# Channel-major decay logs, queries and keys of linear attention in a decoder layer, with a scan for the cumulative decay

### What does this kernel compute?

```python
log_a = log_sigmoid(lra @ gla_w_lr + gla_b_lr) / 16          # per token and key channel
gcum = cumsum(log_a over the tokens of a chunk)
g_mid = gcum at the middle of the chunk;  g_last = gcum at its end
q_mid = q * exp(gcum - g_mid);  k_mid = k * exp(g_mid - gcum)
a_intra = causal(q_mid @ k_mid.T)
o = a_intra @ v + (q * exp(gcum)) @ state
state = state * exp(g_last) + (k * exp(g_last - gcum)).T @ v
```

### Which lines change?

The decay logits are computed with the channel on the partition (four fp32 products per block in place of one), and so are queries and keys (64 products with 128 moving columns in place of 16 with 512). ScalarE writes a `Relu` of the negated logits in addition. A VectorE scan along the tokens sums both terms of the logs; its one chain runs through all four heads. GpSimd subtracts the middle column of each head and makes the three small per-channel columns. ScalarE's two exponentials read that difference from on-chip memory. The unit `D` is gone on PE and VectorE, and only the keys are transposed, back to token-major, for the state update.

```diff
-PE_STEP = [("kqT", "t", 0), ("lra", "s", 0), ("sc", "t", 0), ("wo", "w", 0), ("kv", "s", 0), ("A", "t", 0), ("wo", "w", 1), ("U", "t", 0), ("sc", "t", 1),
-           ("v", "s", 0), ("z", "s", 0), ("v", "s", 1), ("sc", "t", 2), ("o", "t", 0), ("qb", "s", 0), ("qb", "s", 1), ("pt", "t", 0), ("D", "s", 0),
+PE_STEP = [("kmT", "t", 0), ("lra", "s", 0), ("sc", "t", 0), ("wo", "w", 0), ("kv", "s", 0), ("A", "t", 0), ("wo", "w", 1), ("U", "t", 0), ("sc", "t", 1),
+           ("v", "s", 0), ("z", "s", 0), ("v", "s", 1), ("sc", "t", 2), ("o", "t", 0), ("qb", "s", 0), ("qb", "s", 1), ("pt", "t", 0),
            ("sc", "t", 3), ("q", "s", 0), ("k", "s", 0), ("pv", "t", 0), ("r", "s", 0), ("pt", "t", 1), ("r", "s", 1), ("pv", "t", 1), ("swaT", "s", 0),
            ("ga", "s", 0), ("ga", "s", 1), ("xT", "n", 0), ("gb", "s", 0), ("y", "t", 0), ("gb", "s", 1)]
-ACT_STEP = [("kqT", "t", 0), ("lra", "s", 0), ("sc", "t", 0), ("kv", "s", 0), ("v", "s", 0), ("sc", "t", 1), ("z", "s", 0), ("v", "s", 1), ("ln1", "w", 0),
-            ("sc", "t", 2), ("qb", "s", 0), ("qb", "s", 1), ("o", "t", 0), ("D", "s", 0), ("ln", "n", 0), ("sc", "t", 3), ("r", "s", 0), ("r", "s", 1),
+ACT_STEP = [("kmT", "t", 0), ("lra", "s", 0), ("sc", "t", 0), ("kv", "s", 0), ("v", "s", 0), ("sc", "t", 1), ("z", "s", 0), ("v", "s", 1), ("ln1", "w", 0),
+            ("sc", "t", 2), ("qb", "s", 0), ("qb", "s", 1), ("o", "t", 0), ("E", "s", 0), ("ln", "n", 0), ("sc", "t", 3), ("r", "s", 0), ("r", "s", 1),
             ("swaT", "s", 0), ("ga", "s", 0), ("ga", "s", 1), ("xT", "n", 0), ("gb", "s", 0), ("y", "t", 0), ("gb", "s", 1)]
 DVE_STEP = [("sc", "t", 0), ("wo", "w", 0), ("A", "t", 0), ("wo", "w", 1), ("kv", "s", 0), ("sc", "t", 1), ("U", "t", 0), ("ln1", "w", 0), ("sc", "t", 2),
-            ("z", "s", 0), ("ln", "n", 0), ("qb", "s", 0), ("pt", "t", 0), ("qb", "s", 1), ("D", "s", 0), ("o", "t", 0), ("sc", "t", 3), ("q", "s", 0),
+            ("z", "s", 0), ("ln", "n", 0), ("qb", "s", 0), ("pt", "t", 0), ("qb", "s", 1), ("o", "t", 0), ("sc", "t", 3), ("q", "s", 0),
             ("k", "s", 0), ("pv", "t", 0), ("pt", "t", 1), ("pv", "t", 1), ("xT", "n", 0), ("ga", "s", 1)]
-POOL_STEP = [("kv", "s", 0), ("ln1", "w", 0), ("ln", "n", 0), ("qb", "s", 1), ("D", "s", 0), ("y", "t", 0), ("ga", "s", 1)]
...
-        ll = creg.put("ll", [128, 4])
+        ll = creg.put("ll", [128, 2, 4])
+        cmid = creg.put("cmid", [128, 4])
...
         E1 = r2.put("E1", [128, 512])
-        E2 = r2.put("E2", [128, 512])
+        pLx = r2.put("pLx", [128, 513])
+        E2 = pLx[:, 1:513]
...
             def z(s, a):
-                bk = take(0, ("z", s), v_ls, s)
+                bk = take(0, ("z", s), a_z, s, "relu")
                 te.wait_ge(a_lra.sem, a_lra.of(s))
-                done(te.matmul(bk[:, :], lhsT=lraT[:, :], rhs=w_lr[:, :], start=True, stop=True), p_mix, "z", s)
+                for h in range(4):
+                    m = te.matmul(bk[:, h * 128:(h + 1) * 128], lhsT=w_lr[:, h * 128:(h + 1) * 128], rhs=lraT[:, :], start=True, stop=True)
+                done(m, p_mix, "z", s)
 
             def v(s, j):
                 have_w(s, ("v", j))
...
                 have_w(s, ("qb", j))
                 proj(("qb", s, j), s, w512[("qb", j)], v_ropeq, s, j)
 
+            def projT(use, s, w, s0, *event):
+
+                bk = take("proj", use, s0, *event)
+                for h in range(4):
+                    for kc in range(KC):
+                        m = te.matmul(bk[:, h * 128:(h + 1) * 128], lhsT=w[:, kc, h * 128:(h + 1) * 128], rhs=hTs[s % 2][:, kc, :],
+                                      start=(kc == 0), stop=(kc == KC - 1))
+                done(m, p_mix, *use)
+
             def q(s, a):
                 have_w(s, ("q", 0))
-                proj(("q", s, 0), s, w512[("q", 0)], v_qm, s)
+                projT(("q", s, 0), s, w512[("q", 0)], v_qm, s)
 
             def k(s, a):
-                proj(("k", s, 0), s, w512[("k", 0)], v_km, s)
+                projT(("k", s, 0), s, w512[("k", 0)], v_km, s)
 
             def r(s, j):
                 have_w(s, ("r", j))
...
                 have_w(s, ("gb", j))
                 proj(("gb", s, j), s, w512[("gb", j)], a_SB, s, j)
 
-            def D_(s, a):
-
-                bk = take("proj", ("D", s), a_E, s)
-                te.wait_ge(v_ls.sem, v_ls.of(s))
-                done(te.matmul(bk[:, :], lhsT=tri, rhs=zt[:, :], start=True, stop=True), p_mix, "D", s, 0)
-                bk = take(0, ("Lc", s), v_ein, s)
+            def kmT_(t, a):
+                bkb = take(6, ("kmT", t), a_km, t)[:, :].bitcast(BF16)
+                te.wait_ge(v_km.sem, v_km.of(t))
                 for h in range(4):
-                    m = te.matmul(bk[:, 2 * h:2 * h + 2], lhsT=zt[:, h * 128:(h + 1) * 128], rhs=selc, start=True, stop=True)
-                done(m, p_mix, "D", s, 1)
-
-            def kqT_(t, a):
-                bkb = take(6, ("kqT", t), a_kqT, t)[:, :].bitcast(BF16)
-                te.wait_ge(v_km.sem, v_km.of(t))
-                for i in range(8):
-                    src = (km if i < 4 else qm)[:, (i % 4) * 128:(i % 4 + 1) * 128]
-                    m = te.transpose(bkb[:, i * 128:(i + 1) * 128], src, ident_bf[:, :])
-                done(m, p_mix, "kqT", t)
+                    m = te.transpose(bkb[:, h * 128:(h + 1) * 128], kqT[:, h, :], ident_bf[:, :])
+                done(m, p_mix, "kmT", t)
 
             def A_(t, a):
                 bk = take(7, ("A", t), v_AT, t)
-                te.wait_ge(a_kqT.sem, a_kqT.of(t))
+                te.wait_ge(v_qm.sem, v_qm.of(t))
+                te.wait_ge(v_km.sem, v_km.of(t))
                 for h in range(4):
                     m = te.matmul(bk[:, h * 128:(h + 1) * 128], lhsT=kqT[:, h, :], rhs=kqT[:, 4 + h, :], start=True, stop=True)
                 done(m, p_mix, "A", t)
 
             def U_(t, a):
                 te.wait_ge(a_v.sem, a_v.of(t, 1))
+                te.wait_ge(a_km.sem, a_km.of(t))
                 for i in range(2):
                     bk = take(4 + i, ("U", t, i), v_U, t, 2 * i + 1)
                     for h in (2 * i, 2 * i + 1):
...
             def z(s, a):
                 bk = full(p_mix, ("z", s), "z", s)
                 if s:
-                    after(p_mix, "D", s - 1, 1)
+                    after(a_E, s - 1)
+                    after(v_qm, s - 1)
                 act(zt[:, :], bk[:, :], AF.Abs, a_z, s, "abs")
+                act(E1[:, :], bk[:, :], AF.Relu, a_z, s, "relu", scale=-1.0)
                 after(a_z, s, "abs")
                 act(zt[:, :], zt[:, :], AF.Exp, a_z, s, "exp", scale=-1.0)
                 after(a_z, s, "exp")
...
                     after(p_pre, "GT", 0)
                 act(va[s % 2][:, j * 512:(j + 1) * 512], bk[:, :], AF.Copy, a_v, s, j)
 
-            def kqT_(t, a):
-                bkb = full(p_mix, ("kqT", t), "kqT", t)[:, :].bitcast(BF16).rearrange("p (i t) -> p i t", i=8)
+            def kmT_(t, a):
+                bkb = full(p_mix, ("kmT", t), "kmT", t)[:, :].bitcast(BF16)
                 if t:
-                    after(p_mix, "o", t - 1, 1)
-                act(kqT[:, :, :], bkb, AF.Copy, a_kqT, t)
+                    after(p_mix, "U", t - 1, 1)
+                act(km[:, :], bkb[:, 0:512], AF.Copy, a_km, t)
 
             def sc(t, u):
                 after(v_m, t, u)
...
                     after(p_mix, "wo", s - 2, 1)
                 act(qtm[:, 8 * j:8 * j + 8, 16:64], bk[:, :].rearrange("p (h d) -> p h d", d=64)[:, :, 16:64], AF.Copy, a_qtm, s, j)
 
-            def D_(s, a):
-                bk = full(p_mix, ("D", s), "D", s, 0)
-                if s:
-                    after(v_km, s - 1)
-                act(E1[:, :], bk[:, :], AF.Exp, a_E, s, 1, scale=1.0 / 16.0)
-                act(E2[:, :], bk[:, :], AF.Exp, a_E, s, scale=-1.0 / 16.0)
-                after(v_ein, s)
+            def E_(s, a):
+                after(g_sub, s)
+                act(E1[:, :], zt[:, :], AF.Exp, a_E, s, 1, scale=-1.0 / 16.0)
+                after(g_ll, s)
+                act(E2, zt[:, :], AF.Exp, a_E, s, scale=1.0 / 16.0)
+                after(g_ein, s)
                 if s:
                     after(v_U, s - 1, 3)
-                act(ecol[:, :], ein[:, :], AF.Exp, a_e, s, scale=1.0 / 16.0)
+                act(ecol[:, :], ein[:, :], AF.Exp, a_e, s, scale=-1.0 / 16.0)
 
             def o_(t, a):
                 for h in range(4):
...
             def z(s, a):
                 after(a_z, s, "ln")
-                bk = banks[bank_of[("z", s)]]
-                done(ve.scalar_tensor_tensor(out=zt[:, :], in0=bk[:, :], scalar=0.0, in1=zt[:, :], op0=ALU.min, op1=ALU.subtract), v_ls, s)
+                done(ve.tensor_tensor_scan(out=E2, data0=E1[:, :], data1=zt[:, :], initial=0.0, op0=ALU.add, op1=ALU.add), v_pL, s)
 
             def sc(t, u):
                 after(p_mix, "sc", t, u)
...
                     after(g_ktm, s)
```

(83 more changed lines are left out.)

### Where does the old version spend its time?

How to read it: one execution, slowest core, us unless ns; L and a number is a source line. 1 busy time by engine, 2 the same in 40 slices (tenths; PEclk the granted TensorE clock), 3 DMA queues, 4 the chain that set the end, 5 groups by cost and what they waited for, 6 DMA issues and landing times.

```text
span 2613.3 us, 50619 instructions; the slowest of 8 cores (2603.5 to 2613.3 us)
## 1 busy us (share of the span) xinstructions
PE 2356.4 (90%) x14231; PEld 1170.0 (45%) x14486; DVE 1876.9 (72%) x3832; ACT 1524.0 (58%) x3289; POOL 1128.2 (43%) x1542
## 2 busy tenths in 40 slices
PE   1788879999999999999999993799999999999997
PEld 1333444544454445445544543344444444444443
DVE  3567647777777777777777774678787878778785
ACT  1666646666666666666666663455464746455462
POOL 3122053444344445434443441355555554555554
PEclk9899989999999999999999995899999999999999
DMA  9997122443422122200000034411111020211101
GB/s 176 164 184 140 41 89 40 78 64 61 70 50 50 25 50 49 45 22 34 34 34 18 34 114 131 144 59 57 61 42 68 33 81 25 73 49 49 49 33 49
DMA packets 75538, 174.38 MB, mean 67 GB/s; under 512 B 7465, under 2 KB 44841, under 8 KB 74578
## 3 DMA queue, kind: packets, MB, share of 16 engines
q1 hardware_dynamic: 48274, 128.10, 14.7%
q0 software_dynamic: 26992, 43.03, 12.2%
HBM read 180.03 MB, written 51.40 MB: 89 GB/s over the span
## 4 chain that ended last, share of the span: by engine, by line
PE 60%; DVE 14%; ACT 11%; issue 9%; DMA 3%; POOL 2%; DVEq 1%; ACTq 0%; another core or an unknown queue 0%; POOLq 0%; SPq 0%
PE bank L997 21%; PE bank L803 15%; PE bank L1009 11%; ACT P L1030 2%; DVE mrow L1557 2%; DVE bank L1552 2%; DMA w_ga<-w_ada 2%; DVE ya L1633 2%; ACT sq L1030 2%; ACT L1030 2%; PE bank L906 1%; PE bank L824 1%; ACT hp L1030 1%; DVE stats L1418 1%; DVE PTc L1645 1%
## 5 line engine op out<-in xcount | busy, mean ns | idle before, releaser
L997 PE MATMUL bank<-h2T,w_up 128*128 128x512 bf16 x2759 | 611.9, 381 | 24.0 <-DVE acc L1749 14.8
L997 PEld LDWEIGHTS bank<-h2T,w_up 128*128 128x128 bf16 x2816 | 275.7, 98 | 358.3 <-issue 31.4
L1009 PE MATMUL bank<-w_down_sb,fbuf 128*128 128x512 bf16 x1376 | 305.0, 379 | 1.8
L1746 DVE SCALAR_TENSOR_TENSOR acc<-bank,cw,acc 128x511 f32<-128x511 f32 x352 | 261.6, 743 | 44.6 <-ACT acc L1030 36.3
L1030 ACT ACTIVATE acc<-bank,cb,cw 128x512 f32<-128x512 f32 x352 | 272.1, 778 | 32.4 <-POOL fbuf L1966 30.6
L1749 DVE SCALAR_TENSOR_TENSOR acc<-bank,cw,acc 128x510 f32<-128x510 f32 x352 | 263.5, 749 | 37.0 <-DVE acc L1746 0.5
L1966 POOL TENSOR_TENSOR fbuf<-acc,acc 128x512 bf16<-128x512 f32 x176 | 223.9, 1272 | 32.0 <-ACT acc L1030 27.5
L1826 POOL TENSOR_TENSOR rn<-mv,small 128x1 f32<-128x1 f32 x162 | 37.1, 229 | 464.6 <-DVE mv L1423 463.6
L1009 PEld LDWEIGHTS bank<-w_down_sb,fbuf 128*128 128x128 bf16 x1408 | 136.9, 98 | 161.5 <-issue 0.6
L1030 ACT ACTIVATE halo<-bank 128x2 f32<-128x2 f32 x352 | 60.2, 171 | 229.0 <-PE bank L997 166.9
L1552 DVE COPY_PREDICATED bank<-cst,bank 128x256 f32<-128x256 int32 x264 | 110.9, 420 | 111.4 <-PE bank L906 111.3
(11 more groups left out here) (251 smaller groups left out, 4762.6 us busy)
## 6 DMA issues: line engine op xcount, KB each, us to landing
xr<-x_main SPq DMA_DIRECT2D x33, 512.0 KB, 4.8
s_x<-xr SPq DMA_DIRECT2D x33, 512.0 KB, 3.9
xa<-s_x SPq DMA_DIRECT2D x33, 512.0 KB, 3.4
xb<-s_x SPq DMA_DIRECT2D x32, 512.0 KB, 3.4
out<-xb SPq DMA_DIRECT2D x32, 512.0 KB, 2.6
xr<-x_pre SPq DMA_DIRECT2D x31, 512.0 KB, 8.6
s_up<-w_up POOLq DMA_DIRECT2D x8, 1408.0 KB, 16.8
w_up<-s_up SPq DMA_DIRECT2D x11, 1024.0 KB, 9.6
```

The source lines that it names most:

```text
L997: m = te.matmul(bk[:, :], lhsT=w_up[c // 4][:, kc, (c % 4) * 128:(c % 4 + 1) * 128], rhs=h2T[:, kc, :], start=(kc == 0), stop=(kc == KC - 1))
L1009: m = te.matmul(bk[:, :], lhsT=fbuf[:, kk, s * 128:(s + 1) * 128], rhs=w_down[:, kk, half * 512:(half + 1) * 512], start=(kk == 0), stop=( ...
L1746: done(ve.scalar_tensor_tensor(out=a[:, 1:512], in0=bk[:, 0:511], scalar=cw[:, 1, c:c + 1], in1=a[:, 1:512], op0=ALU.mult, op1=ALU.add), v ...
```

### How long did it take before?

| | before |
|---|---|
| median of 3 runs | 2614.7 us |
| profiled execution, span | 2613.3 us (a time of its own beside the span was not recorded) |
| PE busy | 2356.4 us, 90% |
| DVE busy | 1876.9 us, 72% |
| ACT busy | 1524.0 us, 58% |
| POOL busy | 1128.2 us, 43% |
| chain of waits | PE 60%, DVE 14%, ACT 11%, issue 9%, DMA 3%, POOL 2% |

### What was expected?

TensorE was taken as nearly the bound, with a VectorE and ScalarE chain as tight beside it. Of 2.0 us a step shed (66 us over 33 steps), 0.9 counted as real, 30 us off 2614.7: 2585 us, range 2550 to 2620.

### Faster or slower?

New time over old: 1.0086, so slower.

The changed kernel took 2635.58 us (median of 5 runs, the fastest 2632.95), against 2614.7 us (median of 5, the fastest 2613.18). The ratio is 1.0086, 95% interval 1.0063 to 1.0109: slower by 21 us. In some executions the cores of one die show a lower granted clock and take some per cent longer; every ratio here compares executions without that.

The account below looks back on a forecast made before the run.

Parts of the forecast that it names:

- TensorE sheds about 2.0 us a step: TensorE in the mixers: 2.42 us of products and transposes removed, 0.4 us added for logits; 66 us over 33 steps.
- The channel-major projections: Query and key products on TensorE: 64 short ones need 3.6 us a step against 3.7 before, no difference.
- The short fp32 passes: Decay logits on TensorE as eight short passes: up to 0.95 us a step more, 0.4 us assumed.
- Not all of it comes back: The 2.03 us of `D` stood beside a chain to `ybf` that gets no shorter; TensorE will wait before `pv` and `pt`.
- I count 0.9 us a step as real: Part of TensorE's 2.0 us a step in the mixers expected as time gained: 0.9 us a step, 30 us.
- At 218, 200 and 130 of 300 us all have room: VectorE, ScalarE and GpSimd in the mixers, by busy time, can take the operations they gain.
- The way to slower: ScalarE's exponentials wait for GpSimd's subtraction behind two wide passes, delaying fourth probabilities: 1.5 us a step, near 2640 us; slower 0.13.

### Why was the prediction wrong?

I predicted 2585 us, faster with a chance of 0.70; it took 2635.6 us, ratio 1.0086 (1.0063 to 1.0109). The main cause is the list of GpSimd. The change puts a 1.06 us subtraction and three small operations between the two affine passes of one norm and the rstd (one over the standard deviation) of the next. ScalarE, which works its list in order, takes the exponentials 2.2 us and the next block's normalisation (`xn`) 1.6 us later, and the fourth attention probabilities behind them 1.2 us later. The step of 37.55 us becomes 38.28: of the 1.2 us the shorter transposes give back 0.2, and waits further on take up the rest, which was not followed. With the subtraction and the rstd moved ahead of the affine passes, and nothing else, the ratio fell from 1.0086 to 1.0006. With 1.5 us of idle GpSimd work at that place in the unchanged kernel, it rose to 1.0073.

- **TensorE sheds about 2.0 us a step: right in kind, 0.3 us too much.** Its busy time fell from 286.3 to 274.8 us in 300. Counted from start to start in an undisturbed step, the removed unit `D` had held 1.88 us and the four transposes 0.22, where I had put the busy times of their groups, 2.03 and 0.39. The channel-major projections took 1.79 us each (from 961.24 to 963.03), against 1.73 before. The short fp32 passes cost 0.3 us where I put 0.4. That leaves 1.7 us.
- **Not all of it comes back, because `D` stood beside a chain of the same length: right, and more so than I said.** Where `D` stood, TensorE waits 1.77 us for a bank that VectorE reads. Products of the removed size put back there cost nothing: ratio 1.0048 against 1.0086.
- **"I count 0.9 us a step as real": wrong.** This term was mis-sized. Only the shorter transposes came through: between the `y` transposes and the next scores the step is 0.23 us shorter, as four transposes of 0.056 us would have it. With GpSimd's order mended the usual step was 37.39 us against 37.55, and the whole kernel was level with the one before. 30 us were expected and none arrived. The fourth probabilities waited 1.9 us for VectorE's maxima there, and the chain to these starts from `ya` 19.5 us into the step, as before the change. I took part of TensorE's lighter load as gain although I had argued that this chain gets no shorter.
- **"At 218, 200 and 130 of 300 us all have room": this is the step that failed.** A busy share says nothing about where in its list an engine holds what others wait for. ScalarE already stood idle 1.35 us for GpSimd's rstd ahead of `xn`, so that the rstd had no slack. From the start of `xn` to that of `P` lay 1.5 us before and 1.1 us after, when `P` waited for nothing else. That 0.4 us was the whole slack against the 1.6 us that the change inserts, and 1.2 us of it reached `P`. The 1.35 us wait stood in the trace of the kernel before, and I did not look it up.
- **The way to slower: named, with its chance too small.** I gave 0.13 to the exponentials waiting for the subtraction behind the affine passes, with 1.5 us a step and 2640 us. The measured delay of the probabilities was 1.2 us, the step grew by 0.7 us, and the time was 2635.6; that 2640 lies so near is partly luck, as it set 1.5 us a step against a gain that did not come. And I had only half of the way: with the subtraction moved ahead alone, ScalarE waited for the rstd instead and the ratio stayed at 1.0094. Both ways lead through GpSimd and both must be cleared.

The dips of TensorE's clock look like a cause and are not the main one. With the change each core ran 37 to 55 us of the mixers at half clock, before 3 to 7 us. Two steps of the changed kernel, the first with a dip and the second without:

```profile
865.80:904.07 38.27, 35.49 (x292) 21.37 (x295) 27.54 (x66) 25.09 (x60) 18.17 (x24) 0.96 0.17 43
...
942.62:980.90 38.28, 34.09 (x291) 19.92 (x294) 27.39 (x66) 25.09 (x60) 18.17 (x24) 1.00 0.17 43
```

They are equally long: TensorE ran slower in time that it would otherwise have waited. With the pauses filled the dips went away from the third step on, and the step stayed at 38.28 us; the mixers came down by 3 us of the 19. Part of that comes from the last ten or so steps, where one with a dip took 38.2 us in place of 37.7. The whole kernel came down by up to 9 us beside the kernel before, and where the rest of that arises stays open. Once the order on GpSimd is mended a dip costs more: a step with one takes 38.2 in place of 37.4 us.

A second trace that fits the cause is in the changed kernel itself. GpSimd also issues a weight cast of 0.6 us per step at that place, for the first 19 steps only. Behind them the first ten steps take between 37.6 and 38.2 us in place of 38.28, where the kernel before only went from about 37.5 to 37.36.

The Trainium skill, "Perfetto Trace Analysis", section "Identifying Performance Opportunities", tells the reader to optimise the engine with the highest occupancy first, and not to judge TensorE's headroom by its busy share. Under "Optimization Strategy" it adds that one should find the semaphore that blocks the engine in its gaps. This case agrees with both additions: TensorE was busy 286.3 of 300 us and its weight loads 149.5, it lost 11.5 us of work and no time was won, and its gaps were mostly waits for VectorE and ScalarE. My forecast went by the busy share and passed over the gaps.

### What carries over to other kernels?

Before work is moved to an engine with a low busy share, look up where in that engine's list it goes, what stands behind it there, and how long ahead of its use that result is ready. Here 1.6 us inserted ahead of a result with 0.4 us of slack made every step 0.7 us longer. Ask also what the busiest engine waits for in its gaps: here the removed piece stood beside a chain of others and turned into a wait. Put small operations that others need ahead of wide ones that nobody needs soon, but only once their own inputs are there: the rstd put first while its statistics were missing made it 1.0437.

### What did the runs show of the hardware?

- TensorE's granted clock fell to half (1.2 of 2.4 GHz) in 8 to 12 of the last 29 steps of a core, in the step shown here from 884.18 to 887.60 us, after a pause of 1.86 us behind busy work; in other steps pauses of 1.7 to 2.1 us passed without. 32 products of 128 columns then took 3.31 us in place of 1.96, first with a dip and then without:

```profile
884.72 3.31 PE L844 MATMUL bank<-hT,w_q 128*128 128x128 bf16 x32
```

```profile
961.24 1.96 PE L844 MATMUL bank<-hT,w_q 128*128 128x128 bf16 x32
```

  At half clock one product started 107 ns after the other in this trace, and 56 ns at full clock. The Trainium skill, "TensorE: Matmul & The Clock Gate", section "Wait — 56ns, not 53.3ns?", gives 106.7 ns from start to start for 128 columns at 1.2 GHz and 55.6 at 2.4. The trace agrees.
- 32 weight loads and products of 128 columns ran nearly as fast as 8 products of 512: 1.79 against 1.73 us per projection.
- A VectorE scan over 512 fp32 columns took 1226 ns, the pass over 512 columns that it replaced 692. GpSimd's subtraction over 512 fp32 columns took 1051 ns.
